# Expert choice and ranks computed tile by tile in the router phase of a hybrid mLSTM/GLA layer with a hierarchical MoE

**Profile.** One profiled execution on the slowest core, in us unless ns is written; L12 is line 12 of the kernel. 1 busy time (PEld: TensorE's weight loads), 2 busy tenths in 40 slices (PEclk: granted clock), 3 DMA queues, 4 the chain that ended last, 5 costly groups with the idle time before them and its releaser, 6 DMA issues. The chain is left out here.

```text
span 2061.9 us, 29343 instructions
## 1 busy us (share of the span) xinstructions
PE 1878.1 (91%) x9722; PEld 1499.8 (73%) x9723; DVE 934.7 (45%) x2511; ACT 624.8 (30%) x1112; POOL 274.8 (13%) x410
## 2 busy tenths in 40 slices
PE   5799999999999999999997799994899999999990
PEld 3577777877778777787776588874777777777760
DVE  4655655556655566555665533336122222222123
ACT  5543443334433344333443522220011111111113
POOL 3000000000000000000000400011122222222225
PEclk9899999999999999999998799995899999999995
DMA  8977776677766677667776144337499887887738
GB/s 316 368 243 253 252 266 235 220 244 255 264 231 218 246 261 258 227 218 253 264 246 227 63 171 162 147 128 277 158 364 304 301 288 221 267 254 234 215 90 336
DMA packets 131049, 492.15 MB, mean 239 GB/s; under 512 B 17898, under 2 KB 20020, under 8 KB 118724
## 3 DMA queue, kind: packets, MB, share of 16 engines
q1 hardware_dynamic: 111860, 421.95, 57.5%
q0 software_dynamic: 14400, 52.44, 10.5%
q10 hardware_dynamic: 4752, 17.30, 2.2%
HBM read 416.14 MB, written 75.50 MB: 238 GB/s over the span
## 5 line engine op out<-in xcount | busy, mean ns | idle before, releaser
L718 PE MATMUL bank<-w_in_hi,x_hi 128*128 128x512 f32 x952 | 409.6, 430 | 36.4 <-DVE w_ring L1007 18.3
L722 PE MATMUL bank<-w_in_hi,x_lo 128*128 128x512 f32 x952 | 387.3, 407 | 0.0
L719 PE MATMUL bank<-w_ring,x_hi 128*128 128x512 f32 x952 | 387.2, 407 | 0.0
L1767 PE MATMUL bank<-region 128*128 x1536 | 342.5, 381 | 5.5 <-DVE region L1907 5.5
L1767 PEld LDWEIGHTS bank<-region 128*128 128x128 f32 x1536 | 293.8, 191 | 66.2 <-issue 28.1
L718 PEld LDWEIGHTS bank<-w_in_hi,x_hi 128*128 128x128 f32 x952 | 184.8, 194 | 107.2 <-DMA w_ring<-w_split_dram 39.1
L722 PEld LDWEIGHTS bank<-w_in_hi,x_lo 128*128 128x128 f32 x952 | 185.7, 195 | 45.3
L719 PEld LDWEIGHTS bank<-w_ring,x_hi 128*128 128x128 f32 x952 | 185.9, 195 | 34.6
L1791 PE MATMUL bank<-region,hidT 128*128 x376 | 173.7, 605 | 0.0
L1915 DVE TENSOR_TENSOR hid<-silu_gate,bank 128x256 f32<-128x256 f32 x48 | 20.2, 421 | 312.9 <-ACT silu_gate L1695 312.9
L439 POOL TENSOR_TENSOR rs<-ms,mhalf 128x8 f32<-128x8 f32 x17 | 28.0, 1647 | 788.9 <-DVE ms L1219 788.9
(11 more groups left out here) (303 smaller groups left out, 2787.1 us busy)
## 6 DMA issues: line engine op xcount, KB each, us to landing
w_ring<-w_split_dram SPq DMA_DIRECT2D x448, 512.0 KB, 4.5
region<-w_gate SPq DMA_DIRECT2D x32, 1024.0 KB, 5.0
region<-w_up SPq DMA_DIRECT2D x32, 1024.0 KB, 7.3
region<-w_down SPq DMA_DIRECT2D x32, 1024.0 KB, 11.9
w_split_dram<-w_ring SPq DMA_DIRECT2D x28, 512.0 KB, 8.0
yT_dram<-conv_tanh ACTq DMA_DIRECT2D x17, 512.0 KB, 5.5
x_in<-x ACTq DMA_DIRECT2D x16, 512.0 KB, 6.7
yT<-yT_dram SPq DMA_DIRECT2D x16, 512.0 KB, 4.3
```

The costliest lines, as they stand in the source:

```text
L718: nc.tensor.matmul(dst, xhi[:, k, :], hi_w(g, pos, i), start=first, stop=False)
L719: mm = nc.tensor.matmul(dst, xhi[:, k, :], lo_w(g, pos, i), start=False, stop=False)
L722: mm = nc.tensor.matmul(dst, xlo[:, k, :], hi_w(g, pos, i), start=False, stop=last)
L1767: mm = nc.tensor.matmul(bank[2 + p][:, i * D_EXPERT:(i + 1) * D_EXPERT], xT[p][:, k, :], w, start=(k == 0), stop=(k == KT - 1))
```

**Timings so far.**

- median of 3 runs: 2064.0 us (2063.85 to 2065.24)
- profiled execution: its own time, span: 2063.69 us, 2061.9 us
- TensorE busy, over the span: 1878.1 us (91%)
- VectorE busy, over the span: 934.7 us (45%)
- 1300 to 1370 us (router, steady): TensorE, VectorE busy, granted clock: 70.00 us, 24.58 us, 1.00
- 1402 to 1478 us (head of the experts, first blocks): TensorE, VectorE busy, granted clock: 50.17 us, 31.62 us, 0.65
- 1490 to 1530 us (block loop): TensorE, VectorE busy, granted clock: 40.00 us, 8.01 us, 1.00

**Task.**

```python
def hierarchical_moe(xn, wr_g, br_g, wr_e, br_e, w_gate, w_up, w_down):
    p_group = softmax(xt @ wr_g + br_g)                      # 4 groups
    g_sel = argmax(p_group)                                   # top-1 group
    e_logits = (xt @ wr_e + br_e).reshape(n_tok, 4, 8)[g_sel] # 8 experts of it
    top_v, top_i = lax.top_k(e_logits, 2)
    gate = softmax(top_v) * p_sel
    expert = (g_sel * 8 + top_i).reshape(-1)
    ...                                                       # argsort by expert, ranks in it
    padded = (counts + 127) // 128 * 128                      # blocks of 128 slots
    slot = (pad_end - padded)[s_exp] + rank_within_expert
    ...
    # per block of 128 slots with expert e:
    hb = silu(xb @ w_gate[e]) * (xb @ w_up[e]);  yb = hb @ w_down[e]
    # each slot's row times its gate is added to its token's row
```

**Modification.** Router: for each tile, once its logits are written, VectorE now chooses the group and the two experts (one-hots `oh`, maxima `mx`, `chosen`), and TensorE computes that tile's ranks into its 32 columns of bank 7, from a triangular matrix on `chosen` and ones on `run`, the sum of the tiles before. A last matmul gives the counts in bank 6. The constants that this needs are built by GpSimd ahead of the first tile, the others at tile 14 as before. Expert phase: the choice, the count and rank matmuls are gone; `tab` and the group's exponentials stand behind `pos_hot`; `sid` is finished ahead of the block tables; the two priming scatters write 128 short rows (the identity) instead of 128 rows of 1024, and wait for nothing; the 32 matmuls (64 in the trace, as float32 is taken in two) that give `w_slot_of` stand behind block 0's gate and up products and block 1's transposes.

```diff
@@ router, gpsimd @@
+            def choice_constants():
...
+            choice_constants()          # ahead of the first tile
@@ router, tensor @@
+            def rank(i, j, p):
+                pe.wait_ge(chosen_ready, i + 1)
...
+                nc.tensor.matmul(dst, c["tri"][:, :], c["chosen"][:, one, :].rearrange("p o e -> p (o e)"), start=True, stop=False)
+                nc.tensor.matmul(dst, c["ones"][:, :], c["run"][p][:, :], start=False, stop=True).then_inc(rank_done, 1)
...
                 mm.then_inc(lg_ready, 1)
                 if within(i, 2):
                     project1(i + 2, j + 1, p)
+                rank(i, j, p)
...
+            pe.wait_ge(run_ready, 1)
+            nc.tensor.matmul(bank[6][:, 0:N_EXPERTS], c["ones"][:, :], c["run"][TILES % 2][:, :], start=True,
+                             stop=True).then_inc(rank_done, 1)
@@ router, vector: behind the logits of tile i @@
+            def choose(i, j, p):
...
+                v.wait_ge(lg_free, i + 2)
+                link(RED(mx[0], lg, axis=AX.X, op=ALU.max))
+                link(STT(g_eq[:, :], lg, mx[0], c["iota_g"][:, :], ALU.is_equal, ALU.mult))
+                link(RED(g_idx[:, :], g_eq[:, :], axis=AX.X, op=ALU.min))
+                link(TS(g_pen[:, :], c["iota_g"][:, :], g_idx[:, :], NEG, ALU.not_equal, ALU.mult))
+                link(TT(e_lm[:, :].rearrange("p (g e) -> p g e", g=N_GROUPS), le,
+                        g_pen[:, :].unsqueeze(2).to_broadcast([P, N_GROUPS, PER_GROUP]), ALU.add))
+                for k in range(TOP_K):
+                    link(RED(mx[1 + k], e_lm[:, :], axis=AX.X, op=ALU.max))
+                    link(STT(e_eq[:, :], e_lm[:, :], mx[1 + k], c["iota_e"][:, :], ALU.is_equal, ALU.mult))
+                    link(RED(e_idx[:, :], e_eq[:, :], axis=AX.X, op=ALU.min))
+                    link(TS(oh[k], c["iota_e"][:, :], e_idx[:, :], None, ALU.is_equal))
+                    if k == 0:
+                        link(STT(e_lm[:, :], oh[0], 3 * NEG, e_lm[:, :], ALU.mult, ALU.add))
+                TT(chosen, oh[0], oh[1], ALU.add).then_inc(chosen_ready, 1)
+                v.wait_ge(chosen_ready, i + 1)
+                v.wait_ge(rank_done, i + 1)
+                link(TT(c["run"][1 - p][:, :], c["run"][p][:, :].bitcast(F32), chosen.bitcast(F32), ALU.add))
@@ experts, gpsimd @@
-            pool.wait_ge(hot_ready, 1)
             for p in range(2):
-                pool.indirect_dma_start(h_rows, bass.IndirectOffsetOnAxis(ap=cur_y[0][:, 0:1], axis=0),
-                                        pos_hot[:, 0:KT, :].rearrange("p i q -> p (i q)").bitcast(F32), None,
-                                        compute_op=ALU.add).then_inc(yb_free[p], 16)
+                pool.indirect_dma_start(spare_parts, bass.IndirectOffsetOnAxis(ap=cur_y[0][:, 0:1], axis=0),
+                                        c["ident"][:, :], None, compute_op=ALU.add).then_inc(yb_free[p], 16)
                 pool.wait_ge(yb_free[p], 16)
@@ experts, tensor @@
-            pe.wait_ge(oh_ready, 1)
-            nc.tensor.matmul(bank[1][:, :], ones[:, :], chosen, start=True, stop=True).then_inc(count_ready, 1)
-            nc.tensor.matmul(bank[0][:, :], tri[:, :], chosen, start=True, stop=False)
-            for i in range(NT - 1):
...
             pe.wait_ge(tab_ready, 1)
...                                       # tab's transpose, then the 32 matmuls of sid
-            pe.wait_ge(blk_w_ready, TOP_K)
-            for i in range(TOP_K * NT):    # matmuls of w_slot_of
...
             transpose_x(0, 0, 1)
             gate_up(0, 0)
             transpose_x(1, 1, 1)
+            pe.wait_ge(blk_w_ready, TOP_K)
+            for i in range(TOP_K * NT):
+                mm = nc.tensor.matmul(bank[7][:, 0:NB], pos_hot[:, i, :].bitcast(F32), blk_w[:, i, :], start=(i == 0),
+                                      stop=(i == TOP_K * NT - 1))
@@ experts, vector @@
-            first_max(ohg[:, :, :], lg, mx[0], gt, iota_g, G)
...
-            first_max(oh[0], lm, mx[1], tmp, iota_e, E)
...
-            first_max(oh[1], lm, mx[2], tmp, iota_e, E)
...
-            link(RED(count[:, :], bank[1][:, :].rearrange("p (i e) -> p e i", i=NT), axis=AX.X, op=ALU.add))
-            link(TS(cnt_i[:, :], count[:, :], float(P - 1), None, ALU.add))
+            link(TS(cnt_i[:, :], bank[6][:, 0:E], float(P - 1), None, ALU.add))
...                                       # slots, then pos_hot of both choices
-            link(TS(past[:, :], pad_end[0:NB, :], c["tok"][0:NB, 0:1], None, ALU.is_lt))
-            RED(tab[:, :], past[:, :], axis=AX.X, op=ALU.add).then_inc(tab_ready, 1)
-            v.wait_ge(rank_ready, 1)
...
+            link(TS(past[:, :], pad_end[0:NB, :], c["tok"][0:NB, 0:1], None, ALU.is_lt))       # behind pos_hot
+            RED(tab[:, :], past[:, :], axis=AX.X, op=ALU.add).then_inc(tab_ready, 1)
+            TT(gt, lg, mx[0][:, :].unsqueeze(2).to_broadcast([P, NT, G]), ALU.subtract).then_inc(exm, 1)
```

More of the change, by code:

```diff
@@ L1299, in router_phase @@
         lg_free = sem("lg_free")
+        iota_ready, chosen_ready, run_ready, rank_done, arg_seq = (sem("iota_ready"), sem("chosen_ready"), sem("run_ready"),
+                                                                   sem("rank_done"), sem("arg_seq"))
+        g_eq, g_idx, g_pen = sb("g_eq", [P, N_GROUPS]), sb("g_idx", [P, 1]), sb("g_pen", [P, N_GROUPS])
+        e_lm, e_eq, e_idx = sb("e_lm", [P, N_EXPERTS]), sb("e_eq", [P, N_EXPERTS]), sb("e_idx", [P, 1])
         pool_seq = sem("pool_seq2")
@@ L1346, in _, with link, iotas @@
             pool.sem_clear(pool_seq)
-            def constants():
[L1349 to L1354, removed]
+            n = [0]
+            def link(ins):
+                n[0] += 1
+                ins.then_inc(pool_seq, 1)
+                pool.wait_ge(pool_seq, n[0])
+            def iotas(*wanted):
+                for name, pattern, base, partition in wanted:
+                    width = pattern[0][1]
+                    link(pool.iota(iota_i[:, 0:width], pattern=pattern, base=base, channel_multiplier=partition))
+                    link(pool.tensor_copy(c[name][:, :], iota_i[:, 0:width]))
+            def constants():
+                iotas(("iota_b", [[1, NB]], 0, 0), ("iota_p", [[1, P]], 0, 0), ("tok", [[P, TILES]], 1, 1),
+                      ("spare", [[0, 1]], SEQ + 1, 1))
+                pool.sem_clear(pool_seq)
+                n[0] = 0
+            def choice_constants():
                 link(pool.memset(c["zero_i"][:, :], 0))
@@ L1358, in constants @@
                 link(pool.tensor_copy(c["ones"][:, :], unit[:, :]))
+                link(pool.tensor_copy(c["run"][0][:, :], c["zero"][:, :].to_broadcast([P, N_EXPERTS])))
                 link(pool.affine_select(out=unit[:, :], in_=unit[:, :], compare_op=ALU.is_ge, fill=0.0, base=-1,
@@ L1361, in constants @@
                 link(pool.tensor_copy(c["tri"][:, :], unit[:, :]))
[L1362 to L1368, removed]
+                iotas(("iota_e", [[1, N_EXPERTS]], -N_EXPERTS, 0), ("iota_g", [[1, N_GROUPS]], -N_GROUPS, 0))
+                pool.memset(c["zero_i"][:, :], 0).then_inc(iota_ready, 1)
                 pool.sem_clear(pool_seq)
+                n[0] = 0
+            choice_constants()
             def body(i, j, p):
@@ L1415, in _ @@
             pe.sem_inc(lg_free, 1)
+            pe.sem_inc(rank_done, 1)
+            def rank(i, j, p):
+                pe.wait_ge(chosen_ready, i + 1)
+                one = slice(i, i + 1) if isinstance(i, int) else bass.ds(i, 1)
+                cols = slice(i * N_EXPERTS, (i + 1) * N_EXPERTS) if isinstance(i, int) else bass.ds(i * N_EXPERTS, N_EXPERTS)
+                dst = bank[7][:, cols]
+                nc.tensor.matmul(dst, c["tri"][:, :], c["chosen"][:, one, :].rearrange("p o e -> p (o e)"), start=True, stop=False)
+                nc.tensor.matmul(dst, c["ones"][:, :], c["run"][p][:, :], start=False, stop=True).then_inc(rank_done, 1)
             def project1(i, j, p):
@@ L1442, in body @@
                     project1(i + 2, j + 1, p)
+                rank(i, j, p)
             project1(1, 0, 1)
             pe.wait_ge(r_loaded, 64)
+            pe.wait_ge(iota_ready, 1)
             tiles(pe, body)
+            pe.wait_ge(run_ready, 1)
+            nc.tensor.matmul(bank[6][:, 0:N_EXPERTS], c["ones"][:, :], c["run"][TILES % 2][:, :], start=True,
+                             stop=True).then_inc(rank_done, 1)
         @block.vector
@@ L1470, in normed, with link @@
                                                ALU.mult, ALU.mult).then_inc(xn_ready, 1)
+            def choose(i, j, p):
+                one = slice(i, i + 1) if isinstance(i, int) else bass.ds(i, 1)
+                lg = logits[:, one, 0:N_GROUPS].rearrange("p o c -> p (o c)")
+                le = logits[:, one, N_GROUPS:].rearrange("p o (g e) -> p (o g) e", g=N_GROUPS)
+                mx = [m[:, one] for m in c["mx"]]
+                oh = [o[:, one, :].rearrange("p o e -> p (o e)") for o in c["oh"]]
```

(109 more changed lines are left out.)

**Estimate beforehand.** The prediction took TensorE to bound the router, where it would wait for each tile's choice. It summed 36 + 3.8 + 1.6 - 8 to about 33 us slower: 2097 us, range 2080 to 2122, with slower at 0.92.

**Outcome.** Slower: a run takes 2.8% more time than it did.

The changed kernel takes 2120.03 us (median; 2119.24 to 2120.66), the kernel before 2063.93 us (2056.47 to 2065.24). The ratio is 1.0279, 95% interval 1.0255 to 1.0304: 56 us slower, inside the forecast range and well above its likeliest 2097 us.

The account below looks back on a forecast made before the run.

Parts of the forecast that it names:

- TensorE is the bound in the router, without a gap: Router: TensorE is busy without a gap from 1300 to 1370 us and gives each tile 13.6 us.
- the choice comes too late for TensorE: Router: fifteen linked VectorE operations take at least 3.3 us, so `chosen` comes 1.7 us after TensorE could begin the transposes.
- the term of 2.6 us more for each of fourteen tiles, 36 us: Router: late `chosen`, the wait's delay, two rank matmuls and moving addresses add 2.6 us to each of fourteen tiles, 36 us.
- tile 14, with no projection to run beside the choice, adds 3.8 us: Router's tile 14: no projection stands between logits and rank, which adds some 3.8 us.
- building the constants ahead of the first tile costs 1.6 us: Router's start: building the constants ahead of the first tile delays its norm by some 1.6 us.
- the head of the expert phase gives back 8 us: Expert phase head: shorter choice, late `tab`, early small scatters, moved weight matmuls and gather meeting weight loads together gain 8 us.
- the parts that were named: Head: choice saves 8.5 us, `tab` costs about 4, scatters free the first gather, 13.92 us weight matmuls return at 7.5 us.
- The late `tab`: Head: `tab` comes behind both halves of `pos_hot` and TensorE waits for it before all 32 sid matmuls, costing about 4 us.

**Why the prediction was right in direction and too low in size.**

The changed kernel was 56 us slower, and 33 us were forecast. The main cause of the slowdown is TensorE's wait for each tile's choice, 2.58 us of idle time in most tiles of the router. The rank matmuls stand in TensorE's order right ahead of the next tile's transposes and wait for `chosen`. With them moved behind the next tile's router matmul and nothing else changed, the kernel took 2058.2 us instead of 2120.0, a ratio of 0.998 (0.9959 to 1.0001) to the kernel before, although all the added VectorE operations and rank matmuls were still there.

- That TensorE is the bound in the router, without a gap: right. Before the change a tile took 13.61 us with no idle time, so every microsecond of a new wait there was paid.
- That the choice comes too late for TensorE: right in mechanism, small in size. The prediction took fifteen operations 0.22 us apart, some 3.5 us from the start of the logits' operation to the end of `chosen`, and added 0.9 us a tile, without a row for it, for the wait's delay, the two rank matmuls and the addressing; the choice alone took 4.45 us, and the start of the rank matmuls and their own time another 0.4 us. TensorE sat idle for 2.58 us ahead of most rank matmuls; a tile at full clock took 16.64 us, 3.0 us more than before, where 2.6 us were forecast. Part of the length goes with the addressing: in tiles 14 and 15, whose indices are constants, logits to `chosen` took 3.59 us from start to start, 0.24 us an operation; in a tile of the loop, where most of the operations address by a register, 4.26 us, 0.28 us an operation. No run changed the addressing alone. Fewer columns don't help: operations on 4 columns take nearly as long as those on 32 (0.22 and 0.25 us), so the choice for one tile is a chain of fixed costs. The Trainium skill, page "VectorE: DVE Perf Modes", section "The TRN2 errata", says that operations with a source in SBUF pay a fixed cost per instruction, which many small tiles pay many times; the trace agrees: 0.69 us for 512 columns, 0.19 to 0.25 us for 32.
- The step that failed is the term of 2.6 us more for each of fourteen tiles, 36 us. Those tiles took 58.0 us more. 42.4 us is the direct 3.0 us a tile, and 15.6 us is a cost that the prediction left out: the clock. In the changed kernel the granted clock averaged 0.93 over thirteen of these tiles, with tiles at 0.85 that took 19.2 to 19.5 us. When the wait was filled with matmuls that nobody reads, the clock stayed at 1.00, the fourteen tiles took 235.3 instead of 248.6 us, so 13.3 us of the 15.6 came back, and the kernel took 2102.2 us. So the dips come from the idle time and not from the choice's work. The Trainium skill, page "TensorE: Matmul & The Clock Gate", section "HAM oscillation", describes a loop in which a wait for DMA in each pass takes the engine back to its lower clock, in every pass. The trace agrees in part: here the wait is for VectorE, and it takes the clock down in some passes and not in others, with means of 0.85 and 1.00 in tiles of one loop.
- That tile 14, with no projection to run beside the choice, adds 3.8 us: too low, it added 6.9 us to the way from its transposes to the last logits. 2.7 us of that went when the waits of the tiles before it were filled, that is with the clock at its start; the remaining 4.2 us is the choice with nothing beside it.
- That building the constants ahead of the first tile costs 1.6 us: right for the norm, wrong for TensorE. GpSimd's chain of constants took 2.8 us, and the first operation of tile 0's norm on GpSimd came 1.3 us later (3.3 us behind the start of GpSimd's work in the router, 2.0 before). But tile 0's transposes waited for the last load of the router's bias in both kernels, 7.0 and 6.5 us behind that start, so at most 0.5 us reached TensorE.
- That the head of the expert phase gives back 8 us: right, it gave 8.5 us (71.5 to 63.0 us from the last logits to block 1's products), and the parts that were named are there. The choice's absence brings the first count operation 8.4 us forward. Undone one at a time, on the kernel with the rank matmuls moved, the early small scatters were worth 4.0 us (5.1 with block 0's products of equal length), and the weight matmuls behind block 0 were worth 3.3 us (4.3). The late `tab` took back 3.8 us (3.0), where about 4 were forecast. Each of these is one pair of traces, good to about 1 us; the parts overlap and don't add up to the whole.

The sum was 33 us and the outcome 56: 22 us of the difference stand in the fourteen tiles, of which 15.6 us are the clock. The time lies inside the range of 2080 to 2122 us, but 2 us from its upper end, and no term of the sum stood for the clock: that it still fell inside is the width of the range and not the working.

**What to carry to other kernels.**

Work that moves out of a serial head into a saturated loop costs what it adds to the loop's bound engine and what it makes that engine wait: place its consumer in that engine's order by when the result is there, not by where the source has it. Here the rank matmuls cost 58 us right ahead of the next tile's transposes and 2.9 us behind the next tile's router matmul, which turned 56 us of loss into none. The head's gain is another matter: with the wait gone some 5 us of it were left in the trace, too few to tell in the kernel's time (2058.2 against 2061.3 us, interval of the ratio 0.9959 to 1.0001). A short wait in every pass of a matmul loop should be priced with the clock it may take: here 16 us on top of 42. When a chain of small operations is cut to one tile, count operations, not elements, and add the addressing.

**What the runs showed of the hardware.**

- Waits of about 2.6 us in tiles of some 17 us took the granted clock down in some tiles and not in others, and the pattern repeated every four tiles (0.96, 0.85, 0.91, 1.00, then 0.97, 0.85, 0.91, 1.00). Which of the waits brings it down was not settled.
- Eleven matmuls without a reader in the same wait kept it at 1.00 over the thirteen tiles measured.
- The 64 weight matmuls run in 7.26 us behind block 0 at full clock, and in 13.9 us ahead of it, in the kernel before and in the one that puts them back there. In the kernel before the granted clock beside them is 0.50, though they follow one another without a gap; TensorE had been busy for 4.58 of the 19 us from 1403 to 1422 us ahead of them:

```profile
1436.00:1450.00 14.00, 13.82 (x65) 13.42 (x64) 0.36 (x2) 0.00 (x0) 4.68 (x8) 0.50 0.66 155
```

- Two indirect scatters of 512 KB that landed 18.2 us behind their trigger in the kernel before took 22.4 us when more of the weight loads were under way beside them (3.81 and 8.21 MB moved meanwhile).
- Idle time of 3.32 us ahead of the same 32 matmuls was followed by 7.17 us of them at full clock in the kernel before and by 8.86 us, with the granted clock at 0.57 for the first 4 us, in the one with the weight matmuls put back.
